# Fifteen stages in one block, with waits per bank and tensor, and first products among a neighbour's last steps

### Which function is being tuned?

```python
def hybrid_layer(x, ctx, c, ...):                       # first block
    h_lat = rmsnorm(x, norm_g) * (1.0 + sc_l) + sh_l
    pl = split_proj(h_lat @ w_in + b_in)                # 13 pieces
    y_a = (a_b * short_conv(a_c * a_x) * silu(a_z)) @ w_br_a
    y_f = (fourier_mix(f_u) * silu(f_z)) @ w_br_f
    y_c = (neighbourhood_attention(q, k, v, ctx) * silu(c_z)) @ w_br_c
    x_new = x + gt_l * ((sig(g_a) * y_a + sig(g_f) * y_f + sig(g_c) * y_c) @ w_out)
...
u = rms_norm(h, norm_mix_pre)                           # second block
y_a, y_b, y_c, y_m = hgrn2_mixer(...), pool_mixer(...), dsa_mixer(...), mem_attention(...)
for bi, y in enumerate((y_a, y_b, y_c, y_m)):
    merged += sigmoid(u @ w_gate[bi]) * (y @ w_branch[bi])
h = h + rms_norm(merged @ w_out, norm_mix_post)
u = rms_norm(h, norm_ffn_pre)
h = h + rms_norm((silu(gt) * up) @ w_ffn_down, norm_ffn_post)   # gt, up = u @ w_ffn_gate_up
```

### What was edited?

All stages stand in one block. Each semaphore of a stage gets a twin, and stages take turns between the two (`turn`). Where a stage reuses a bank or a tensor's place, its first use waits for the count that the neighbour left in `ended`. Ahead of these waits the stage does what needs none of them: rounding weights and, on TensorE, its first product. In the two projections and the recurrence, quarters of the next stage's first two products (12 matmuls each) stand among the last steps; the projections draw ahead the two quarters over the first 512 tokens of each chunk, the recurrence all four. The sums of a merge are taken into the projection in the order in which they end (`TILES_LAST`). Some banks and some loads are moved for it.

```diff
+    def whole(self):
+        return self.sem, self.base
+    def turn(self):
+        (self.sem, self.base), self.other = self.other, (self.sem, self.base)
...
+        def next_stage():
+            for s in turning:
+                s.turn()
...
-            with ExitStack() as sc, nc.Block() as block:
+            with ExitStack() as sc:
...
     # merge, TensorE
+                            if u == 0 and bank_free:
+                                pe.wait_ge(*bank_free)
                             pe.wait_ge(evicted.sem, evicted.at(u - 1, i, U))
                             product(pe, (2 * u, i, per), wide(ps[2 * (u % 2)])).then_inc(used.sem, 1)
                             split_ready(pe, 2 * u + 1, i, per)
+                            if u == 0:
+                                pe.wait_ge(*y_done)
...
     # Fourier, SyncE and TensorE
+                    sp.wait_ge(*added)
                     sp.dma_start(cos_t[:], ...)
...
-                    pe.wait_ge(side_loaded.sem, side_loaded.at(4))
                     with pe.Fori(0, N) as i:
                         split_ready(pe, 0, i, 2)
+                        pe.wait_ge(*gates[0])
                         product(pe, (0, i, 2), wide(ps[0])).then_inc(used.sem, 1)
...
+                        pe.wait_ge(side_loaded.sem, side_loaded.at(4))
                         pe.wait_ge(tr_evicted.sem, tr_evicted.at(1, i, 1))
...
+        TILES_LAST = (6, 7, 4, 5, 2, 3, 0, 1)
...
+        def half_ahead(pe, first, m, n):
+            if n == 0:
+                split_ready(pe, first + m, 0, 0)
+            product(pe, (first + m, 0, 0), wide(ps[m]), part=(n, 4))
...
     # first projection, SyncE and the end of TensorE
                     keep(J - 1)
-                    sp.wait_ge(stored.sem, stored.at(J))
...
+                    pe.wait_ge(lo_ready2.sem, lo_ready2.at(KT // 2))
+                    pe.wait_ge(y_ready.sem, y_ready.at(KT // 2))
+                    pe.wait_ge(evicted.sem, evicted.at(J - 2))
+                    ahead(pe, J, 0, 0)
                     stats(1)
+                    ahead(pe, J, 0, 1)
                     spread(1)
+                    pe.wait_ge(evicted.sem, evicted.at(J))
+                    ahead(pe, J, 1, 0)
+                    ahead(pe, J, 1, 1)
...
     # recurrence, the start and the end of TensorE
-                    pe.wait_ge(side_loaded.sem, side_loaded.at(1))
+                    pe.wait_ge(*h_done[0])
+                    pe.wait_ge(*h_done[1])
                     for m in (0, 1):
-                        for n in range(4):
+                        for n in (2, 3):
                             quarter(m, n)
...
                     level(3, 6, ps[2])
+                    pe.wait_ge(evicted.sem, evicted.at(11))
+                    quarter_ahead(0, 0)
                     taken(22, 12)
                     level(3, 7, ps[3])
+                    quarter_ahead(0, 1)
...
                     weigh(1, ps[2])
+                    pe.wait_ge(evicted.sem, evicted.at(12))
+                    quarter_ahead(1, 0)
+                    quarter_ahead(1, 1)
+                    quarter_ahead(1, 2)
                     pe.wait_ge(evicted2.sem, evicted2.at(24))
                     turn_back(1, ps[3])
+                    quarter_ahead(1, 3)
...
     # second projection, the end of TensorE
+                    ahead(pe, J, 0, 0)
                     pe.wait_ge(sum_ready.sem, sum_ready.at(2 * (KT - 1)))
                     stats(ssq[:, 1])
+                    ahead(pe, J, 0, 1)
                     spread(ps[3][:, HALF:], 4, diag[:, 0])
+                    pe.wait_ge(evicted.sem, evicted.at(J))
                     for m in range(KT):
+                        if m in (1, 4):
+                            ahead(pe, J, 1, m // 4)
                         pe.wait_ge(aux3.sem, aux3.at(KT + m + 1))
...
     # sparse attention, TensorE
+                    split_ready(pe, 0, 0, 2)
+                    pe.wait_ge(*gates[0])
+                    product(pe, (0, 0, 2), wide(ps[0])).then_inc(used.sem, 1)
+                    pe.wait_ge(*gates[1])
                     for c in (0, HALF):
...
```

More of the change, by code:

```diff
@@ L171, in first_then_second_block @@
         ps = [ctx.enter_context(nc.psum_tensor(f"ps{n}", [P, 2 * HALF], F32)) for n in range(4)]
[L174 to L180, removed]
+        loaded = [kept_signal(f"weights_loaded{s}", 16) for s in range(2)]
+        rounded = kept_signal("weights_rounded")
+        split = kept_signal("weights_split")
+        used = kept_signal("weights_used")
+        const_loaded = kept_signal("const_loaded", 16)
+        x_loaded = kept_signal("x_loaded", 16)
         side_loaded = signal("side_loaded", 16)
         tabs = [signal(f"table_loaded{s}", 16) for s in range(2)]
-        stored = signal("stored", 16)
+        stored = kept_signal("stored", 16)
         ada_loaded = [signal(f"ada_loaded{s}", 16) for s in range(3)]
@@ L218, in first_then_second_block @@
         dve_steps = Steps(signal("dve_steps"))
-        top_steps = Steps(signal("top_steps"))
+        top_steps = Steps(kept_signal("top_steps"))
         pool_steps = Steps(signal("pool_steps"))
         chunks = [0]
+        ended = {}
         def column(name, t=0, n=1):
@@ L284, in split_ready, with product @@
             pe.wait_ge(split.sem, half_after(split, m, half, i, per))
-        def product(pe, chunk, outs, kt=KT, arrived=None, part=(0, 1)):
-            order = [(k, o) for o in outs for k in range(kt)] if arrived is None else \
-                    [(k, o) for k in range(kt) for o in outs]
+        def product(pe, chunk, outs, kt=KT, arrived=None, part=(0, 1), ks=None):
+            ks = ks or range(kt)
+            order = [(k, o) for o in outs for k in ks]
             for k, (dst, hi, lo) in order[len(order) * part[0] // part[1]:len(order) * (part[0] + 1) // part[1]]:
@@ L388, in _ @@
                     pool.memset(ones[:], 1.0).then_inc(mod_ready.sem, 1)
+                    for s in later_list:
+                        pool.sem_inc(s, CREDIT)
                     pool.wait_ge(stat_ready.sem, stat_ready.at(1))
@@ L1008, in attention @@
                 s.passed(n)
+            ended["y"] = y_ready.whole()
+            ended["bank"] = None
+            next_stage()
             chunk_passed(16)
@@ L1049, in merge @@
                 adds = [(u, b) for u, (_, b) in enumerate(units) if b > 0 or accumulate]
+                y_done, bank_free = ended["y"], ended["bank"]
                 @block.sync
                 def _(sp):
+                    if early or residual_gate is not None:
+                        sp.wait_ge(*y_done)
                     if early:
@@ L1117, in _ @@
                         dve.wait_ge(sum_ready.sem, sum_ready.at(1))
-                        dve.tensor_tensor(gate_t[:], ps[0][:, 0:KT], column("b_ada", 2 * KT, KT), ALU.add)
+                        dve.tensor_tensor(gate_t[:], ps[1][:, 0:KT], column("b_ada", 2 * KT, KT), ALU.add).then_inc(stat_ready.sem, 1)
                 @block.tensor
@@ L1148, in merge @@
                 sq_ready.passed(KT)
+                stat_ready.passed(1)
+            ended["gates"] = [(evicted.sem, evicted.at(n)) for n in (-1, 0)]
+            ended["terms"] = [(evicted2.sem, evicted2.at(n)) for n in (-1, 0)]
+            ended["sums"] = o_evicted.whole() if adds else None
+            ended["tiles"] = [(o_evicted.sem, o_evicted.at(k % 2 - 1 - k // 2 * 2)) for k in range(KT)]
+            ended["residual_gate"] = stat_ready.whole()
+            next_stage()
             chunk_passed(per * N)
@@ L1245, in convolution @@
                 s.passed(n)
+            ended["y"] = y_ready.whole()
+            ended["bank"] = evicted.sem, evicted.at(-1)
+            next_stage()
             chunk_passed(4 * N)
@@ L1398, in token_half, with project_first @@
             return x[:, m, c * HALF:c * HALF + HALF]
-        def project_first(w, acc, res, following, kept, kept_rstd):
+        TILES_LAST = (6, 7, 4, 5, 2, 3, 0, 1)
+        def project_first(w, acc, res, following, kept, kept_rstd, ahead):
             J = 2 * KT
-            with ExitStack() as sc, nc.Block() as block:
+            gates, terms, added, tile_added = ended["gates"], ended["terms"], ended["sums"], ended["tiles"]
+            with ExitStack() as sc:
                 xres = sb(sc, "xres", [P, 2, HALF])
@@ L1476, in squares @@
                         act.activation(to[:, 1], x, ACT.Square, scale=column("final_g", m)).then_inc(sq_ready.sem, 1)
-                    high(0, 0)
+                    act.wait_ge(used.sem, after(used, -2, 0, 0))
+                    for k in TILES_LAST[:6]:
+                        act.wait_ge(*tile_added[k])
+                        high(0, k)
                     round_chunk(act, 1, 0, 0)
-                    for k in range(1, KT):
+                    for k in TILES_LAST[6:]:
+                        act.wait_ge(*tile_added[k])
                         high(0, k)
+                    act.wait_ge(*added)
```

(60 more changed lines are left out.)

183 lines of the change are left out of this document (131 added, 52 removed).

### What did one profiled run look like?

The page is one execution under the profiler, slowest core; times in us unless marked ns, Lnnn a source line. Parts: engine busy times, 40 slices in busy tenths (PEclk is TensorE's granted clock), DMA queues, the critical chain, the costliest instruction groups (busy, mean ns, idle before and its releaser), DMA issues. The chain is left out here.

```text
span 3313.0 us, 38426 instructions
## 1 busy us (share of the span) xinstructions
PE 3048.4 (92%) x14387; PEld 2442.3 (74%) x14387; DVE 1351.2 (41%) x2160; ACT 952.9 (29%) x1569; POOL 1008.3 (30%) x797
## 2 busy tenths in 40 slices
PE   5999989999988998898988999888986999999998
PEld 2788768777866877787757888655865888888886
DVE  3244430111011024454366999943076233332325
ACT  3344532122223234222255222143233111111112
POOL 1444222222312344211212333300454323233332
PEclk9999999999999999899999999988996999999999
DMA  4211021111110223100101111101121111111112
GB/s 180 59 36 36 10 86 44 51 44 32 51 59 33 88 70 108 43 27 13 52 26 34 49 48 49 43 2 67 52 71 37 45 51 45 50 47 48 50 45 76
DMA packets 261410, 170.53 MB, mean 51 GB/s; under 512 B 23556, under 2 KB 249404, under 8 KB 260157
## 3 DMA queue, kind: packets, MB, share of 16 engines
q1 hardware_dynamic: 259442, 163.76, 16.6%
q10 hardware_dynamic: 1867, 5.41, 0.4%
HBM read 160.69 MB, written 8.45 MB: 51 GB/s over the span
## 5 line engine op out<-in xcount | busy, mean ns | idle before, releaser
L300 PE MATMUL ps<-h_hi,w_hi 128*128 128x512 f32 x2880 | 1153.3, 400 | 106.2 <-DMA chan<-k_chan 13.4
L300 PE MATMUL ps<-h_lo,w_hi 128*128 128x512 f32 x2880 | 1135.6, 394 | 0.0
L300 PE MATMUL ps<-h_hi,w_lo 128*128 128x512 f32 x2880 | 1134.4, 394 | 0.0
L280 POOL TENSOR_TENSOR w_lo<-raw,w_hi 128x512 fp32r<-128x512 f32 (+2 forms) x556 | 656.0, 1201 | 1411.3 <-ACT w_hi L273 1411.3
L300 PEld LDWEIGHTS ps<-h_hi,w_hi 128*128 128x128 f32 x2880 | 549.6, 191 | 235.4 <-issue 90.1
L300 PEld LDWEIGHTS ps<-h_hi,w_lo 128*128 128x128 f32 x2880 | 548.3, 190 | 117.6
L300 PEld LDWEIGHTS ps<-h_lo,w_hi 128*128 128x128 f32 x2880 | 550.3, 191 | 113.6 <-issue 2.4
L273 ACT ACTIVATE w_hi<-raw 128x512 fp32r<-128x512 f32 (+2 forms) x556 | 288.2, 567 | 906.2 <-PE ps L300 679.6
L3246 DVE TENSOR_TENSOR act<-gate,ps 128x1024 f32<-128x1024 f32 x22 | 26.9, 1221 | 456.4 <-PE ps L300 456.4
L3255 DVE TENSOR_TENSOR acc<-acc,ps 128x1024 f32<-128x1024 f32 x160 | 195.4, 1221 | 28.5 <-PE ps L3298 28.5
L1111 DVE TENSOR_TENSOR part<-sig,ps 128x1024 f32<-128x1024 f32 x40 | 48.6, 1215 | 364.5 <-PE ps L300 282.4
(11 more groups left out here) (416 smaller groups left out, 3556.6 us busy)
## 6 DMA issues: line engine op xcount, KB each, us to landing
raw<-in_w_in SPq DMA_DIRECT2D x88, 512.0 KB, 4.0
raw<-in_w_ffn_gate_up SPq DMA_DIRECT2D x44, 512.0 KB, 3.7
raw<-in_w_out SPq DMA_DIRECT2D x32, 512.0 KB, 3.6
raw<-in_w_gate SPq DMA_DIRECT2D x32, 512.0 KB, 3.6
raw<-in_w_ffn_down SPq DMA_DIRECT2D x22, 512.0 KB, 3.5
w_ada<-in_w_ada SPq DMA_DIRECT2D x8, 1024.0 KB, 5.1
x_tok<-in_x ACTq DMA_DIRECT2D x1, 4096.0 KB, 20.4
residual_gate<-in_w_ada SPq DMA_DIRECT2D x8, 512.0 KB
```

Of the source, the lines that this page charges most:

```text
L280: pool.tensor_tensor(w_lo[:, s, cut], raw[:, s, cut], w_hi[:, s, cut].bitcast(F32), ALU.subtract).then_inc(split.sem, 1)
L300: last = pe.matmul(dst, w[:, chunk[0] % 2, k], x(k), start=(k == 0 and n == 0), stop=(k == kt - 1 and n == 2))
```

### How fast was the old version?

| | |
|---|---|
| median time, 3 runs | 3315.31 us |
| span of the profiled execution | 3313.0 us |
| TensorE busy | 3048.4 us (92%) |
| VectorE, ScalarE, GpSimd busy | 1351.2, 952.9, 1008.3 us |

### What did the forecast say?

TensorE was taken to bound the kernel, busy for 92% of the span. Whole products 55, new data 14, normalisation chains 39, clock 5, less 6 for new waits and instructions: 107 us won, so 3208 us, range 3180 to 3242.

### Faster or slower?

The kernel now needs 2.9% less time.

The changed kernel takes 3218.56 us (median of 4 runs, 3217.15 to 3218.89) where the kernel before takes 3315.59 us: a ratio of 0.9709, with a 95% interval from 0.9695 to 0.9722. That is 97.0 us less.

A forecast was written before the change was run, and what follows sets the result against it.

The forecast's parts named there:

- That TensorE bounds the kernel: Whole kernel: TensorE is busy for 92% of the span; only 264.6 us idle, and low-clock time, can be won.
- most waits at a stage's end are not for data: Fifteen stage ends: TensorE's next first product waits 111.8 us in all, mostly not for data.
- The nine ends at which a whole product was put where the barrier stood: A product of about 10.9 us replaces the barrier's wait, taking 58.8 us nearly whole, say 55.
- The three places that wait for new data: Ahead of the first attention product and the two projections: 14 us won of 8.4 + 5.7 + 10.6 us.
- The three chains of normalisation: Ends of both projections and the recurrence: products drawn ahead fill TensorE's standstills, winning 15 + 11 + 13 = 39 us.
- the load of the recurrence's masks: Ahead of the recurrence: 13.0 us of waiting are for masks loaded only after the block has ended.
- The clock: Long waits lower TensorE's clock, 0.50 in one stretch and 0.88 in the next; fewer slow matmuls win 5 us.
- new waits: New waits and instructions that the change brings: a cost of 6 us.
- The way to a slower kernel: Sixteen half-clock quarter products ahead of the statistics cost 38 us, chains hide every removed barrier: 3353 us; slower 0.02.

### Why was the prediction right, and which of its terms were not?

The main cause: TensorE now does the first products of a stage while other engines finish the stage before. Undoing only that, and the finer wait in the convolution, and leaving all fifteen barriers out, gives 3311.41 us against 3315.55 us before the change and 3218.56 us with it. So some 93 of the 97 us come from the order of TensorE's products and their finer waits, and 4 us from the barriers and the rest of the change (moved loads, earlier starts of other engines) together. The barriers still had to go: a product that stands behind one cannot start before it.

- That TensorE bounds the kernel and that the change can win only in its idle time and where its clock is low was right: 75.2 us of idle time and 22.4 us of busy time went, 97.6 us of the span.
- The step that most waits at a stage's end are not for data was half right. At the nine ends named next TensorE's first product needs none of the last results of the stage before, as the prediction said, and so it could be put ahead of the wait. But the time was that of data chains, and not of the barrier: with one block, and the first products put back, TensorE waits nearly as long, 7.8 and 7.9 us for GpSimd's last share of a branch, 9.8 us for VectorE's scores, 9.9 us for GpSimd's sum. A row that names a block only tells what came last.
- The nine ends at which a whole product was put where the barrier stood were to give 55 of 58.8 us and gave 30 (58.8 less the 28.7 us that are left). Five ends fell to nothing, among them the 13.4 us ahead of the Fourier stage. Four did not: three merges now wait 6.9, 7.9 and 4.4 us for their third chunk of weights, because its load stands in SyncE's queue behind a wait for the neighbour and 4 MB of other data. With that load first the kernel takes 3193.13 us, and these three waits go. The fourth is the memory attention, 8.9 us before and 9.5 us after: the load of its tokens waits for the indexer's last scores, so load, norm and the wait for them come behind the same chain. That last cause is read from the code and the trace (the load is issued at 1652.85 us, as soon as the last score is done) and was not tried alone.
- The three places that wait for new data were to give 14 us and gave 8.5: the first attention's 8.4 us went, the two merges ahead of the projections stayed (5.5 to 5.9 and 5.7 to 5.2 us). The other 4.9 us that were counted for the second projection lie inside the stage and are unchanged.
- The three chains of normalisation (at the ends of the two projections and of the recurrence) were to give 39 us and gave 28.8. Of the 13.0 us that the prediction put down to the load of the recurrence's masks, the load itself took the last 3.2 us (issued at 1336.0 us, TensorE starts at 1339.23); nearly all before that was the projection's normalisation. With the quarter products put back and no barrier, 9.6 us of waiting for `h_lo` are left there. The prediction counted 12.1 and 17.3 us at the other two ends, where the timeline has 15.2 and 19.4. The first projection (13.6 for 15) and the recurrence (11.5 for 11) came as forecast; the second projection gave 3.7 and not 13. There two of the four quarter products (12 matmuls each) stand among the statistics on which the last normalisation hangs, and none is left for the 9.6 us behind them. With these two moved behind the matmuls that spread the last statistics, the statistics take 4.3 us less and the last wait is 3.19 us.
- The clock was the term most off: 5 us forecast, 22.4 us measured. The mean granted clock rose from 0.960 to 0.975, some 104 us less of the span at the lower of its two levels, and the same matmuls took 3026.0 us instead of 3048.4. More than half of the 104 us is time in which TensorE stood idle. With the records of the clock and of the busy time laid over each other, 155.5 us of busy time lay at the lower level before and 111.0 us after; work there takes about twice as long (0.43 us for 0.23), and half of the 44.5 us between the two is 22 us. The forecast had looked at one end and not at all of them.
- Not foreseen were 8.0 us inside the convolution. Its first product of a turn waited for the eviction of the whole turn before, 2.65 us three times; it now waits for the eviction of its own bank alone.

Added up: 30 + 8.5 + 28.8 + 8.0 + 22.4 = 97.7 us, against the forecast 107. The three terms of waits came out 25, 5.5 and 10.2 us short, of which 6 us had been allowed for as new waits; the clock (17.4 us over) and the convolution (8.0 us) made up 25 of the remaining 35, so the time lay 10 us above the forecast and inside its range.

The way to a slower kernel, quarter products at half clock in front of the statistics, was real in one place, the end of the second projection, and cost 4.3 us there. Taken together the quarters paid: with all sixteen put back into their own stage the kernel took 3249.8 us, 31.2 us more. Whether some of them cost anything at the other two ends was not tried.

The Trainium skill, in "Perfetto Trace Analysis", section "Optimization Strategy", tells the reader to look at the gaps of the engine one is after and to find the semaphore that each waits on and the instruction that will update it. The trace of the kernel before shows why one has to go that far: the gap of 8.25 us ahead of the merge behind the convolution carries the name of a block, and only the timeline around it, where GpSimd's share ends 0.68 us before TensorE starts, or the run with one block and the first products put back, shows the instruction.

The Trainium skill, in "TensorE: Matmul & The Clock Gate", section "Wait — 56ns, not 53.3ns?", gives matmuls of 512 columns 426.7 ns from start to start at 1.2 GHz and 215.7 ns at 2.4 GHz. The trace of the changed kernel agrees at the lower level (0.43 us, from 2446.27 to 2446.70) and is a little slower at the higher (0.23 us, from 439.74 to 439.97, with a load of weights for each).

### What carries over to other kernels?

A wait that the profile puts down to a barrier can be, as here, almost wholly a wait for the slowest chain of the stage. Then taking the barrier away gives little by itself; what pays is what it allows, work for the bounding engine that needs none of that chain, put ahead of the wait. Then look what the earlier start runs into: the next load in the queue has to be issued ahead of bulk loads that wait for the neighbour, and work put into a gap must not stand ahead of a step that the chain hangs on. Count the clock over all the gaps that close, as it gave nearly a quarter of this gain.

### What did the runs show of the hardware that was not expected?

While TensorE ran small matmuls without a pause, its clock stayed low, and once it fell. With the two quarter products at the end of the second projection moved away, 64 matmuls of one column took 13.78 us, 215 ns each. The clock had fallen in the wait of 2.87 us ahead of them, and the windows of this run (length, busy, granted clock, DMA share, GB/s) show the lower level (0.50, 1.2 GHz) in a stretch that is busy throughout:

```profile
2450.00:2460.00 10.00, 10.00 (x47) 0.50 0.01 2
```

In the changed kernel, with products of 512 columns among them, 24 of the same matmuls took 2.78 us, 116 ns each, and the same stretch shows 0.80:

```profile
2450.00:2460.00 10.00, 10.00 (x59) 0.80 0.01 2
```

The last 32 of them follow a quarter product without a wait, from 2457.82 to 2462.06 us, and in that stretch, busy throughout, the clock falls:

```profile
2458.00:2460.00 2.00, 2.00 (x19) 1.00 0.00 0
2460.00:2462.00 2.00, 2.00 (x14) 0.69 0.00 0
```

So here a quarter product that delayed the chain also sped up the small steps behind it, and moving the two away gave 4.3 us instead of 9.
